# Third norm's transposes between the groups of the last projection, router in halves, and one turn of weight loads taken ahead of a wait

## The chip, the cores and the metric

The kernel runs on one core of one Trainium2 chip. The metric is device time in microseconds (us) of one execution. Beside it stands one execution under the hardware profiler, whose rows are what this text argues from; its times are counted from the first instruction of that execution.

## What is computed

One layer of a decoder trunk for 512 tokens of 1024 numbers, in float32. The change touches its third part only, which begins where the second residual sum `x` is complete:

```python
    x = x + memory_cross_attention(...)          # ends in  o @ wo
    x = x + hier_moe(rms_norm(x, ffn_norm_g), ...)

def hier_moe(h, w_coarse, b_coarse, w_fine, b_fine, w_gate, w_up, w_down):
    p_coarse = softmax(ht @ w_coarse + b_coarse)            # 4 groups
    grp = argmax(p_coarse)
    fine = (ht @ w_fine + b_fine) of the chosen group        # 4 experts of 16
    top_p, top_i = top_k(softmax(fine), 2)
    ...
    for e in range(16):
        he = silu(ht @ w_gate[e]) * (ht @ w_up[e])           # 1024 -> 512
        y = y + combine[:, e:e + 1] * (he @ w_down[e])       # 512 -> 1024
```

## The kernel before, in words

The five engines run programs of their own and meet at semaphores; each program's order is written out by hand. The tokens are four tiles of 128 (t = 0 to 3). A product of two float32 matrices is made of three matmuls: each operand is split into a rounded part (`hi`, copied by ScalarE) and the rest (`lo`, subtracted by VectorE).

**The last projection.** The piece `xo3` is the last quarter of `wo`. TensorE makes four groups of 12 matmuls (128 x 512), one for each token tile, each in a PSUM bank of its own (`ps[0]` to `ps[3]`). When a group is done, VectorE adds it to the residual in `X` (`evacuate`, counted by `evac["dve"]`).

**The third norm and the router.** Each tile of `X` is transposed by TensorE (`norm_transposes(N3 + t)`: eight transposes into two of the four banks `ps[4]` to `ps[7]`; even and odd tiles take turns, so a tile's transposes also wait until the tile two before it has been read, `ntp_lo`). ScalarE copies the halves (`norm_hi`), VectorE subtracts (`norm_lo`), and the result stands in `ahi` and `alo`. ScalarE also squares each tile (`square_last`), GpSimd makes the reciprocal root, and VectorE writes the normed tile to `H3` (`norm_last`), which SyncE stores to HBM (`h3d`); the residual goes to `xod`. The router's product (`narrow`) runs over two pairs of tiles, 16 matmuls of 256 columns for each pair (`ps[0]`, `ps[1]`); it uses the un-normed transposes, and the root is multiplied in afterwards. ScalarE copies it out (`router_out`), four small matmuls for each pair turn it back to tokens (`to_tokens`), and VectorE works out groups, experts and ranks in a long chain of small operations. TensorE idles meanwhile.

**The expert part.** Experts are worked off in turns of 96 rows. Turn 0 takes expert 0 and needs no list: its rows are picked by a matmul, and its four pieces of weights (m = 0 to 3) are multiplied in plain float32. Within it, after piece m = 0, TensorE makes the lists (`lists`), VectorE writes them (`ltok`, `lwt`, counted by `list_done`) and after them the table of experts (`etab`, counted by `route_done`), and GpSimd gathers the 96 rows of turn 1 from `h3d` with an indirect DMA (`gather`, counted by `xg_in`). Before piece m = 3 TensorE waits for these rows:

```python
                if m == 3:
                    pe.wait_ge(xg_in, 16)
                    xg_transposes()
```

From turn 1 on each turn is 72 matmuls of 512 columns, 12 transposes, and six pieces of weights of 1 MB (128 rows of 8 KB), which SyncE loads into a ring of twelve buffers. SyncE's queue is in program order: a wait in it holds all loads behind it. `used` counts the pieces that TensorE is done with (m = 0 to 3 of turn 0 are the first four), `lo_done` those that VectorE has split. SyncE loads the gate weights of expert 2 (`load_expert(wg, 2, ...)`), then waits for `route_done`, reads the number of turns and the experts' numbers from `etab`, and only then loads the pieces of turn 2 (up weights of expert 2, down of 1, gate of 3). The table's first 16 entries are the experts 0 to 15 in order.

Of the kernel before, what the change touches and what calls it, by code (L numbers as in the profile page):

```python
# [24 lines left out]
P = 128  # L25
D = 1024
KD = D // P
T = 512
NT = T // P
# [22 lines left out]
KF = FF // P  # L52
# [27 lines left out]
def build(nc, A, C, out):  # L80

    O = offsets()
    with ExitStack() as ctx:
# [513 lines left out]
        def _(sp):  # L597
# [94 lines left out]
            for m in (10, 11):  # L692
                load_expert(wg, 2, m % 2, m)

            sp.wait_ge(route_done, 1)
            pairs = sp.value_load(etab[0:1, MAXCH:MAXCH + 1], min_val=NEXP // 2 - 1, max_val=(MAXCH - 3) // 2)
            def load_turn(j, m0, loads):
                for i, (w, e) in enumerate(loads):

                    sp.wait_ge(lo_done, 6 * (j - 2) + (ND + i + 1))  # L700
                    if i < 4 and m0 == RING:
                        sp.wait_ge(used, i + 1)
                    load_expert(w, e, i % 2, m0 + i)

            def expert_of(c):
# [2 lines left out]
            def load_middle(j, m0):  # L708
                e, before, after = expert_of(j), expert_of(j - 1), expert_of(j + 1)
                load_turn(j, m0, ((wu, e), (wu, e), (wd, before), (wd, before), (wg, after), (wg, after)))  # L710

            with sp.Fori(1, pairs) as h:
                load_middle(2 * h, RING)
                load_middle(2 * h + 1, MRAW)
            load_middle(2 * pairs, RING)
            e, before = expert_of(2 * pairs + 1), expert_of(2 * pairs)
            load_turn(2 * pairs + 1, MRAW, ((wu, e), (wu, e), (wd, before), (wd, before), (wd, e), (wd, e)))

# [148 lines left out]
        def _(act):  # L867
# [37 lines left out]
            def norm_hi(q, dst, t):  # L905

                for b in range(2):
                    act.wait_ge(ntp_done, 2 * q + b + 1)
                    src = ps[4 + 2 * (q % 2) + b][:, :].rearrange("p (k t) -> p k t", k=4)
                    a.activation(dst[:, 4 * b:4 * b + 4, t * P:(t + 1) * P], src, ACT.Copy).then_inc(ntp_hi, 1)  # L910
# [303 lines left out]
            def square_last(t):  # L1214

                act.wait_ge(evac["dve"], evacs(of_piece[ND - 1][t], "dve"))
                square(N3 + t, X[:, t, :], H3[:, t, :])
# [4 lines left out]
                a.activation(rT[:, 2 * P * b:2 * P * (b + 1)], ps[b][0:2 * ROUT_W, 0:2 * P], ACT.Copy).then_inc(rT_done, 1)  # L1222

            act.wait_ge(PX.pv_done, PX.njobs)
            for t in range(3):
                square_last(t)
            for t in range(NT):
                norm_hi(N3 + t, ahi, t)
            router_out(0)
            square_last(3)  # L1230
            router_out(1)
# [98 lines left out]
        def _(dve):  # L1330
# [404 lines left out]
            def norm_last(t):  # L1735

                norm(N3 + t, X[:, t, :], H3[:, t, :])

            evacuate(ND - 1, (0, 1))
            norm_last(0)  # L1740
            evacuate(ND - 1, (2,))
            norm_last(1)
            norm_lo(N3, alo, ahi, 0)
            evacuate(ND - 1, (3,))
            for t in range(1, NT):
                norm_lo(N3 + t, alo, ahi, t)
            norm_last(2)

            R = work[:, 0:2048]
# [224 lines left out]
        def _(pe):  # L1974
            mm = nc.tensor.matmul

            def three(out_, ahi_, alo_, bhi_, blo_, first, last):

                mm(out_, ahi_, bhi_, start=first, stop=False)  # L1979
                mm(out_, ahi_, blo_, start=False, stop=False)  # L1980
                return mm(out_, alo_, bhi_, start=False, stop=last)  # L1981
# [19 lines left out]
            def dense(n, only=range(NT)):  # L2001
# [8 lines left out]
                for g in of_piece[n]:  # L2010
# [19 lines left out]
                    if kind == "H":  # L2030
                        tc = slice(idx * P, (idx + 1) * P)
                        h4, l4 = (x[:, n % SPLIT, :].rearrange("p (k n) -> p k n", k=KF) for x in (whi, wlo))
                        for k in range(KF):
                            kk = KF * c0 + k
                            ins = three(bank[:, :], xh[:, kk, tc], xl[:, kk, tc], h4[:, k, :], l4[:, k, :],
                                        kk == 0, kk == KD - 1)
                        ins.then_inc(grp_done, 1)
                        if (ORDER[n], idx) == ("xo3", 2):
                            norm_transposes(N3, X[:, 0, :])
                        continue  # L2040
                    for k in range(KD):
                        if kind == "F":
# [73 lines left out]
            norm_transposes(NX, tok[:, 0, :])  # L2116
            dense(0)
            dense(1)
            def narrow(bank, w2, n, t0, w):

                for k in range(KD):
                    x_hi, x_lo = ahi[:, k, t0:t0 + w], alo[:, k, t0:t0 + w]
                    if k == KD - 1:
                        mm(bank[0:n, 0:w], w2[:, k, 0:n], x_lo, start=False, stop=False)
                    ins = mm(bank[0:2 * n, 0:w], w2[:, k, :], x_hi, start=(k == 0), stop=(k == KD - 1))
                    if k < KD - 1:
                        mm(bank[0:n, 0:w], w2[:, k, 0:n], x_lo, start=False, stop=False)
                return ins
# [210 lines left out]
            dense(KEY["xo0"], (2, 3))  # L2339
            for n in range(KEY["xo1"], ND):  # L2340
                dense(n)
            for t in range(1, NT):
                norm_transposes(N3 + t, X[:, t, :])

            pe.wait_ge(sm_lo, 2)
            pe.wait_ge(evac["dve"], evacs(len(groups) - 1, "dve"))
            for b in range(2):
                pe.wait_ge(ntp_lo, 2 * (N3 + 2 * b + 2))
                narrow(ps[b], wrt2, ROUT_W, 2 * P * b, 2 * P).then_inc(route_mm, 1)
            for b in range(2):  # L2350
                pe.wait_ge(rT_done, b + 1)
                ins = to_tokens(ps[2], rT, fold_r, ROUT_W, range(2 * b, 2 * b + 2))
# [218 lines left out]
```

## Time and profile before

| | |
|---|---|
| time, median of 3 runs | 785.29 us (783.92 to 785.39) |
| time of the profiled execution | 785.04 us |
| span of its instructions | 783.2 us |
| TensorE busy | 750.9 us, 96% of the span |
| VectorE, ScalarE, GpSimd busy | 537.5, 456.6, 183.6 us |
| HBM traffic | 166.90 MB by DMA, 213 GB/s on average |

The span runs from the first to the last instruction; the time has 1.8 us more around it. A busy share is an average over stages: what a stage is worth is read from that stage's own rows.

### The profile page before, as it was taken

The page shows a single profiled execution, that of the slowest core. Times are in us where ns is not written, and L with a number is a line of the kernel's source. Part 1 is how long each engine was busy: PE and PEld are TensorE (multiplying, and loading weights), DVE is VectorE, ACT ScalarE, POOL GpSimd, SP SyncE. Part 2 cuts the span into 40 slices and gives each one's busy share as a digit, 9 for nine tenths or more (in the row PEclk, how much of TensorE's full clock was granted, in tenths as well). Part 3 has the DMA queues.
Part 4 walks back from the last instruction along what each step waited for, and adds up shares of the span by engine and source line. Part 5 has one row for each costly group of instructions (what it writes and reads, how often), then busy time and mean ns, then how long its engine had stood idle before and what let it go on. Part 6 is the DMA issues. An engine that isn't in the chain of part 4 may idle for free.

```text
span 783.2 us, 11553 instructions
## 1 busy us (share of the span) xinstructions
PE 750.9 (96%) x4124; PEld 581.8 (74%) x4124; DVE 537.5 (69%) x711; ACT 456.6 (58%) x665; POOL 183.6 (23%) x185
## 2 busy tenths in 40 slices
PE   4999999999999999999999969999999999999994
PEld 3978789777788889888788854677777777777763
DVE  4435369588782546632464389699989888999986
ACT  4455663387784245532442252578878878787852
POOL 3800023000000101000000010245555444555312
PEclk9999999999999999999999989999999999999998
DMA  9933531000405334532103768999999999999962
GB/s 298 228 100 125 159 96 59 1 2 2 156 8 188 135 107 151 197 113 104 54 2 107 304 236 320 392 378 382 381 369 376 379 373 369 385 382 381 383 232 107
DMA packets 61903, 166.90 MB, mean 213 GB/s; under 512 B 8224, under 2 KB 36192, under 8 KB 49576
## 3 DMA queue, kind: packets, MB, share of 16 engines
q1 hardware_dynamic: 56376, 150.69, 52.0%
q0 software_dynamic: 4480, 12.48, 6.7%
q10 hardware_dynamic: 1008, 3.21, 1.1%
q8 instruction: 25, 0.41, 0.2%
q14 instruction: 14, 0.11, 0.0%
HBM read 153.44 MB, written 12.85 MB: 212 GB/s over the span
## 4 chain that ended last, share of the span: by engine, by line
PE 90%; DVE 4%; ACT 2%; DMA 1%; issue 1%; POOL 0%; SPq 0%; POOLq 0%; ACTq 0%; DVEq 0%
PE ps L1979 23%; PE ps L1981 22%; PE ps L1980 22%; PE ps L2252 3%; PE ps L2200 3%; PE ps L2178 2%; PE ps L2450 2%; PE ps L2290 2%; PE ps L2181 1%; PE ps L2427 1%; PE ps L2111 1%; PE ps L2369 1%; DMA raw<-in_w_in 1%; PE ps L2182 1%; DVE wlo L1357 1%
## 5 line engine op out<-in xcount | busy, mean ns | idle before, releaser
L1357 DVE TENSOR_TENSOR wlo<-raw,whi 128x2048 fp32r<-128x2048 f32 x29 | 66.4, 2291 | 78.5 <-ACT whi L878 78.4
L1979 PE MATMUL ps<-whi,mhi 128*96 128x512 f32 (+1 forms) x276 | 109.8, 398 | 1.2 <-DVE mlo L1910 1.2
L1981 PE MATMUL ps<-whi,mlo 128*96 128x512 f32 (+1 forms) x276 | 108.8, 394 | 0.0
L1980 PE MATMUL ps<-wlo,mhi 128*96 128x512 f32 (+1 forms) x276 | 108.2, 392 | 0.0
L1372 DVE TENSOR_TENSOR wlo<-arena,whi 128x2048 fp32r<-128x2048 f32 x39 | 89.3, 2290 | 17.4 <-ACT whi L897 17.4
L741 POOL TENSOR_SCALAR stat<-stat 128x1 f32<-128x1 f32 x18 | 11.3, 629 | 353.2 <-ACT tok L903 206.7
L897 ACT ACTIVATE whi<-arena 128x2048 fp32r<-128x2048 f32 x39 | 74.8, 1917 | 26.8 <-PE ps L1981 26.8
L878 ACT ACTIVATE whi<-raw 128x2048 fp32r<-128x2048 f32 x29 | 55.4, 1910 | 48.5 <-PE ps L1981 48.4
L1979 PE MATMUL ps<-ahi,whi 128*128 128x512 f32 x192 | 75.6, 394 | 0.0
L1981 PE MATMUL ps<-ahi,wlo 128*128 128x512 f32 x192 | 74.8, 390 | 0.0
L1980 PE MATMUL ps<-alo,whi 128*128 128x512 f32 x192 | 74.8, 390 | 0.0
L1979 PE MATMUL ps<-whi,ahi 128*128 128x512 f32 (+1 forms) x192 | 71.2, 371 | 3.2 <-DVE alo L1391 3.2
L1981 PE MATMUL ps<-whi,alo 128*128 128x512 f32 (+1 forms) x192 | 69.0, 359 | 0.0
L1980 PE MATMUL ps<-wlo,ahi 128*128 128x512 f32 (+1 forms) x192 | 69.0, 359 | 0.0
L805 POOL TENSOR_TENSOR yidx<-ltok,zeroi 96x1 int32<-96x1 int32 x14 | 61.9, 4421 | 0.3
L1979 PEld LDWEIGHTS ps<-whi,mhi 128*96 128x96 f32 (+1 forms) x276 | 45.4, 164 | 18.6 <-issue 1.7
L1981 PEld LDWEIGHTS ps<-whi,mlo 128*96 128x96 f32 (+1 forms) x276 | 45.3, 164 | 18.3
L1980 PEld LDWEIGHTS ps<-wlo,mhi 128*96 128x96 f32 (+1 forms) x276 | 45.5, 165 | 17.7 <-issue 0.3
L1979 PE MATMUL ps<-s_hi,mhi 128*96 128x512 f32 x124 | 49.6, 400 | 0.0
L1981 PE MATMUL ps<-s_hi,mlo 128*96 128x512 f32 x124 | 48.8, 393 | 0.0
L1980 PE MATMUL ps<-s_lo,mhi 128*96 128x512 f32 x124 | 48.7, 393 | 0.0
L808 POOL TENSOR_TENSOR yw<-lwt,spare 96x1 f32<-96x1 f32 x14 | 21.9, 1567 | 102.2 <-DMA xod<-tok,yidx 102.2
(396 smaller groups left out, 1696.3 us busy)
## 6 DMA issues: line engine op xcount, KB each, us to landing
arena<-in_exp_w_gate SPq DMA_DIRECT2D x30, 1024.0 KB, 18.3
arena<-in_exp_w_up SPq DMA_DIRECT2D x17, 1024.0 KB, 18.0
raw_a<-in_exp_w_down SPq DMA_DIRECT2D x16, 1024.0 KB, 20.4
raw<-in_exp_w_up SPq DMA_DIRECT2D x15, 1024.0 KB, 18.8
arena<-in_exp_w_down SPq DMA_DIRECT2D x9, 1024.0 KB, 22.3
raw<-in_exp_w_down SPq DMA_DIRECT2D x7, 1024.0 KB, 20.7
raw<-in_w_in SPq DMA_DIRECT2D x5, 1024.0 KB, 6.8
raw<-in_w_in SPq DMA_DIRECT2D x10, 512.0 KB, 5.5
```

The lines of the kernel that those rows point to most:

```text
L805: pool.tensor_tensor(dst[0:CHUNK, :], ltok[0:CHUNK, bass.ds(c, 1)], zeroi[0:CHUNK, :], ALU.add).then_inc(steps, 1)
L808: pool.tensor_tensor(yw[0:CHUNK, :], lwt[0:CHUNK, bass.ds(c, 1)], spare[0:CHUNK, 0:1], ALU.add)\
L878: a.activation(whi[:, n % SPLIT, :], raw[:, n % RAW, :], ACT.Copy).then_inc(hi_done, 1)
L897: a.activation(moe_split(m)[0], moe_raw(m), ACT.Copy).then_inc(hi_done, 5 if m == 4 and h is None else 1)
L1357: v.tensor_tensor(wlo[:, n % SPLIT, :], raw[:, n % RAW, :], whi[:, n % SPLIT, :].bitcast(F32), ALU.subtract).then_inc(lo_done, 1)
L1372: v.tensor_tensor(lo, moe_raw(m), hi.bitcast(F32), ALU.subtract).then_inc(lo_done, 5 if m == 4 and h is None else 1)
L1979: mm(out_, ahi_, bhi_, start=first, stop=False)
L1980: mm(out_, ahi_, blo_, start=False, stop=False)
L1981: return mm(out_, alo_, bhi_, start=False, stop=last)
L2178: mm(out_, Qf[:, h, qc], Kf[:, h, 0:P * nb], start=True, stop=False)
L2200: ins = nc.tensor.transpose(ps[3 + t % 3][:, P * b:P * (b + 1)], Pr[u % len(Pr)][:, P * b:P * (b + 1)], ident[:, :])
L2252: ins = mm(bank[DH * e:DH * (e + 1), 0:P], val, pt[:, c:c + P], start=(kind == "f" and k == 0), stop=(kind != "s" and k == nb - 1))
```

## The change

On TensorE, the transposes of tiles 0 and 1 now stand behind the groups of tiles 1 and 2 of `xo3`, those of tile 2 in the middle of the group of tile 3 and those of tile 3 between the two halves of the router's first pair. Each pair of the router is cut in two halves of four of the eight `k`; the halves of the second pair wait for the halves of tile 3's `norm_lo`. ScalarE and VectorE take `square_last`, `norm_hi`, `norm_lo`, `norm_last` and `evacuate` in an order to match. On SyncE, the six loads of turn 2 stand ahead of the wait for `route_done`, with the experts' numbers written as constants, and the loop over the later turns is rolled by one turn, so that it makes the same loads as before.

```diff
@@ -692 +692 @@
             for m in (10, 11):
                 load_expert(wg, 2, m % 2, m)
 
+            for i, (w, e) in enumerate(((wu, 2), (wu, 2), (wd, 1), (wd, 1), (wg, 3), (wg, 3))):
+                sp.wait_ge(lo_done, ND + i + 1)
+                if i < 4:
+                    sp.wait_ge(used, i + 1)
+                load_expert(w, e, i % 2, RING + i)
+
             sp.wait_ge(route_done, 1)
             pairs = sp.value_load(etab[0:1, MAXCH:MAXCH + 1], min_val=NEXP // 2 - 1, max_val=(MAXCH - 3) // 2)
             def load_turn(j, m0, loads):
                 for i, (w, e) in enumerate(loads):
 
                     sp.wait_ge(lo_done, 6 * (j - 2) + (ND + i + 1))
-                    if i < 4 and m0 == RING:
-                        sp.wait_ge(used, i + 1)
                     load_expert(w, e, i % 2, m0 + i)
 
             def expert_of(c):
@@ -710 +714 @@
                 load_turn(j, m0, ((wu, e), (wu, e), (wd, before), (wd, before), (wg, after), (wg, after)))
 
             with sp.Fori(1, pairs) as h:
-                load_middle(2 * h, RING)
                 load_middle(2 * h + 1, MRAW)
-            load_middle(2 * pairs, RING)
+                load_middle(2 * h + 2, RING)
             e, before = expert_of(2 * pairs + 1), expert_of(2 * pairs)
             load_turn(2 * pairs + 1, MRAW, ((wu, e), (wu, e), (wd, before), (wd, before), (wd, e), (wd, e)))
 
@@ -1222 +1225 @@
                 a.activation(rT[:, 2 * P * b:2 * P * (b + 1)], ps[b][0:2 * ROUT_W, 0:2 * P], ACT.Copy).then_inc(rT_done, 1)
 
             act.wait_ge(PX.pv_done, PX.njobs)
-            for t in range(3):
-                square_last(t)
-            for t in range(NT):
-                norm_hi(N3 + t, ahi, t)
+            square_last(0)
+            square_last(1)
+            norm_hi(N3, ahi, 0)
+            norm_hi(N3 + 1, ahi, 1)
+            square_last(2)
+            norm_hi(N3 + 2, ahi, 2)
+            norm_hi(N3 + 3, ahi, 3)
             router_out(0)
             square_last(3)
             router_out(1)
@@ -1738 +1744 @@
 
             evacuate(ND - 1, (0, 1))
             norm_last(0)
+            norm_lo(N3, alo, ahi, 0)
             evacuate(ND - 1, (2,))
+            norm_lo(N3 + 1, alo, ahi, 1)
             norm_last(1)
-            norm_lo(N3, alo, ahi, 0)
             evacuate(ND - 1, (3,))
-            for t in range(1, NT):
-                norm_lo(N3 + t, alo, ahi, t)
+            norm_lo(N3 + 2, alo, ahi, 2)
+            norm_lo(N3 + 3, alo, ahi, 3)
             norm_last(2)
 
             R = work[:, 0:2048]
@@ -2032 +2039 @@
                         h4, l4 = (x[:, n % SPLIT, :].rearrange("p (k n) -> p k n", k=KF) for x in (whi, wlo))
                         for k in range(KF):
                             kk = KF * c0 + k
+                            if (ORDER[n], idx, k) == ("xo3", NT - 1, KF // 2):
+                                norm_transposes(N3 + 2, X[:, 2, :])
                             ins = three(bank[:, :], xh[:, kk, tc], xl[:, kk, tc], h4[:, k, :], l4[:, k, :],
                                         kk == 0, kk == KD - 1)
                         ins.then_inc(grp_done, 1)
-                        if (ORDER[n], idx) == ("xo3", 2):
-                            norm_transposes(N3, X[:, 0, :])
+                        if ORDER[n] == "xo3" and 0 < idx < NT - 1:
+                            norm_transposes(N3 + idx - 1, X[:, idx - 1, :])
                         continue
                     for k in range(KD):
                         if kind == "F":
@@ -2116 +2125 @@
             norm_transposes(NX, tok[:, 0, :])
             dense(0)
             dense(1)
-            def narrow(bank, w2, n, t0, w):
-
-                for k in range(KD):
+            def narrow(bank, w2, n, t0, w, ks=range(KD)):
+
+                for k in ks:
                     x_hi, x_lo = ahi[:, k, t0:t0 + w], alo[:, k, t0:t0 + w]
                     if k == KD - 1:
                         mm(bank[0:n, 0:w], w2[:, k, 0:n], x_lo, start=False, stop=False)
@@ -2339 +2348 @@
             dense(KEY["xo0"], (2, 3))
             for n in range(KEY["xo1"], ND):
                 dense(n)
-            for t in range(1, NT):
-                norm_transposes(N3 + t, X[:, t, :])
-
             pe.wait_ge(sm_lo, 2)
-            pe.wait_ge(evac["dve"], evacs(len(groups) - 1, "dve"))
+            pe.wait_ge(evac["dve"], evacs(of_piece[ND - 1][1], "dve"))
+            pe.wait_ge(ntp_lo, 2 * (N3 + 2))
+            narrow(ps[0], wrt2, ROUT_W, 0, 2 * P, range(KF))
+            norm_transposes(N3 + 3, X[:, 3, :])
+            narrow(ps[0], wrt2, ROUT_W, 0, 2 * P, range(KF, KD)).then_inc(route_mm, 1)
             for b in range(2):
-                pe.wait_ge(ntp_lo, 2 * (N3 + 2 * b + 2))
-                narrow(ps[b], wrt2, ROUT_W, 2 * P * b, 2 * P).then_inc(route_mm, 1)
+                pe.wait_ge(ntp_lo, 2 * (N3 + NT) + b - 1)
+                ins = narrow(ps[1], wrt2, ROUT_W, 2 * P, 2 * P, range(KF * b, KF * b + KF))
+            ins.then_inc(route_mm, 1)
             for b in range(2):
                 pe.wait_ge(rT_done, b + 1)
                 ins = to_tokens(ps[2], rT, fold_r, ROUT_W, range(2 * b, 2 * b + 2))
```

On TensorE, around the last group of `xo3` (the 12 matmuls on `ahi` and `alo` with `whi` and `wlo`), the transposes are the rows on `ident,arena`, and the router's matmuls those on `wrt`. Before:

```order
L1979 MATMUL ps<-whi,ahi 128x512
L1980 MATMUL ps<-wlo,ahi 128x512
L1981 MATMUL ps<-whi,alo 128x512
L2111 MATMUL ps<-ident,arena 128x128 x24
L2125 MATMUL ps<-ahi,wrt 40x256
L2127 MATMUL ps<-alo,wrt 20x256
```

And in the change, from the middle of that group to the middle of the router's first pair:

```order
L1988 MATMUL ps<-whi,alo 128x512
L2120 MATMUL ps<-ident,arena 128x128 x8
L1986 MATMUL ps<-whi,ahi 128x512
...
L1988 MATMUL ps<-whi,alo 128x512
L2134 MATMUL ps<-ahi,wrt 40x256
L2136 MATMUL ps<-alo,wrt 20x256
...
L2120 MATMUL ps<-ident,arena 128x128 x8
L2134 MATMUL ps<-ahi,wrt 40x256
```

The 24 transposes that stood in one row behind the group are spread: 8 ahead of the last group, 8 in its middle, 8 inside the router's first pair.

On VectorE at the same place, rows on `ps,arena` are `evacuate`, rows on `gbc` are `norm_last`, and rows on `alo` are `norm_lo` (two to a tile). Before:

```order
L1499 TENSOR_TENSOR arena<-ps,arena 128x512 x2
L1384 SCALAR_TENSOR_TENSOR arena<-arena,stat,gbc 128x128x8
L1499 TENSOR_TENSOR arena<-ps,arena 128x512
L1384 SCALAR_TENSOR_TENSOR arena<-arena,stat,gbc 128x128x8
L1391 TENSOR_TENSOR alo<-ps,ahi 128x4x128 x2
L1499 TENSOR_TENSOR arena<-ps,arena 128x512
L1391 TENSOR_TENSOR alo<-ps,ahi 128x4x128 x6
L1384 SCALAR_TENSOR_TENSOR arena<-arena,stat,gbc 128x128x8
```

In the change:

```order
L1505 TENSOR_TENSOR arena<-ps,arena 128x512 x2
L1390 SCALAR_TENSOR_TENSOR arena<-arena,stat,gbc 128x128x8
L1397 TENSOR_TENSOR alo<-ps,ahi 128x4x128 x2
L1505 TENSOR_TENSOR arena<-ps,arena 128x512
L1397 TENSOR_TENSOR alo<-ps,ahi 128x4x128 x2
L1390 SCALAR_TENSOR_TENSOR arena<-arena,stat,gbc 128x128x8
L1505 TENSOR_TENSOR arena<-ps,arena 128x512
L1397 TENSOR_TENSOR alo<-ps,ahi 128x4x128 x4
L1390 SCALAR_TENSOR_TENSOR arena<-arena,stat,gbc 128x128x8
```

Two tiles' `norm_lo` now stand ahead of the last `evacuate`, where one stood before.

On SyncE, from the gate weights of expert 2 on (`moe_piece_used` is `used`; the branch opens the loop). Before:

```order
L661 DMA arena<-in_exp_w_gate 128x2048 [waits h3_out3,h3_out2,pick_mm,h3_out1,h3_out0]
L661 DMA arena<-in_exp_w_gate 128x2048
L696 TENSOR_LOAD etab [waits route_done]
L696 ISA x2
L712 UNCONDITIONAL_BRANCH
...
L661 ISA [waits moe_piece_used,lo_done]
L661 DMA raw<-in_exp_w_up 128x2048
```

In the change:

```order
L661 DMA arena<-in_exp_w_gate 128x2048 [waits h3_out3,h3_out2,pick_mm,h3_out1,h3_out0]
L661 DMA arena<-in_exp_w_gate 128x2048
L661 DMA raw<-in_exp_w_up 128x2048 [waits moe_piece_used,lo_done] x2
L661 DMA raw<-in_exp_w_down 128x2048 [waits moe_piece_used,lo_done]
L661 DMA arena<-in_exp_w_down 128x2048 [waits moe_piece_used,lo_done]
L661 DMA arena<-in_exp_w_gate 128x2048 [waits lo_done] x2
L702 TENSOR_LOAD etab [waits route_done]
```

The six loads now come straight behind the gate weights, and what is left ahead of the first two are their own waits for `used` and `lo_done`.

## Rows read from the trace of the kernel before

**Rows 1.** Page, the chain that ended last, shares of the span by engine.

```profile
PE 90%; DVE 4%; ACT 2%; DMA 1%; issue 1%; POOL 0%; SPq 0%; POOLq 0%; ACTq 0%; DVEq 0%
```

**Rows 2.** Timeline of TensorE: start, length, line, tiles; in brackets idle before, releaser.

```profile
452.52 1.91 PE L2111 MATMUL ps<-ident,arena 128*128 128x128 f32 x16
455.22 1.06 PE L2111 MATMUL ps<-ident,arena 128*128 128x128 f32 x8 [0.79 <-DVE alo L1391]
456.04 0.36 PE L2125 MATMUL ps<-ahi,wrt 128*40 128x256 f32 x1
...
459.76 0.28 PE L2125 MATMUL ps<-ahi,wrt 128*40 128x256 f32 x1
...
466.11 0.43 PE L2359 MATMUL ps<-work,bfc 128*128 128x16 bf16 x10 [4.99 <-DVE work L1792]
```

**Rows 3.** Timelines of VectorE and, last row, ScalarE over the same stretch.

```profile
449.71 2.12 DVE L1384 SCALAR_TENSOR_TENSOR arena<-arena,stat,gbc 128x1024 f32<-128x1024 f32 x1
...
452.86 0.68 DVE L1499 TENSOR_TENSOR arena<-ps,arena 128x512 f32<-128x512 f32 x1
...
456.52 1.29 DVE L1391 TENSOR_TENSOR alo<-ps,ahi 128x512 fp32r<-128x512 f32 x2 [0.24 <-ACT ahi L910]
...
461.16 0.24 DVE L1759 TENSOR_TENSOR work<-ps,stat 128x80 f32<-128x80 f32 x1 [1.33 <-PE ps L2132]
...
455.89 1.08 ACT L910 ACTIVATE ahi<-ps 128x512 fp32r<-128x512 f32 x2 [0.67 <-PE ps L2111]
```

**Rows 4.** Timelines of TensorE and, last row, its weight loads, turn 0.

```profile
482.06 7.04 PE L2450 MATMUL ps<-raw,tok 128*96 128x512 f32 x16
489.05 0.85 PE L2427 MATMUL ps<-ident,tok 96*128 96x96 f32 x8
489.01 0.70 PEld L2427 LDWEIGHTS ps<-ident,tok 96*128 96x128 f32 x8 [0.77 <-issue]
```

**Rows 5.** Timeline of GpSimd: the gathers of turns 1 and 2.

```profile
483.74 1.05 POOL L816 DMA_INDIRECT tok<-h3d,ltok  x1 [0.68 <-issue]
490.68 0.92 POOL L816 DMA_INDIRECT tok<-h3d,ltok  x1 [5.89 <-PE ps L2427]
```

**Rows 6.** DMA issues, median us to landing: first gather, second gather, all later ones.

```profile
tok<-h3d,ltok POOLq DMA_INDIRECT x1, 5.2
tok<-h3d,ltok POOLq DMA_INDIRECT x1, 9.8
tok<-h3d,xidx POOLq DMA_INDIRECT x13, 8.7
```

**Rows 7.** Timelines of SyncE's DMA issues and of VectorE (split of piece 4; `route_done`).

```profile
477.89 0.81 SPq L661 DMA_DIRECT2D arena<-in_exp_w_gate  x2
487.83 1.03 SPq L661 DMA_DIRECT2D raw<-in_exp_w_up  x2
479.70 2.29 DVE L1372 TENSOR_TENSOR wlo<-arena,whi 128x2048 fp32r<-128x2048 f32 x1
484.48 0.15 DVE L1893 TENSOR_SCALAR etab<-work 128x1 int32<-128x1 f32 x1
```

**Rows 8.** Stretches: busy us of each engine, TensorE clock, DMA share, GB/s.

```profile
480.00:485.00 5.00, 5.00 (x26) 2.68 (x25) 4.40 (x13) 1.48 (x1) 1.16 (x2) 1.00 0.91 370
485.00:488.50 3.50, 3.50 (x9) 1.30 (x8) 3.46 (x3) 1.88 (x2) 0.00 (x0) 1.00 0.42 138
505.00:755.00 250.00, 250.00 (x1188) 177.79 (x1187) 225.35 (x142) 199.92 (x170) 128.93 (x99) 1.00 1.00 372
```

**Rows 9.** Stretches, same columns, around TensorE's idle time behind the router.

```profile
461.10:465.10 4.00, 0.02 (x1) 0.00 (x0) 3.39 (x17) 3.06 (x3) 0.00 (x0) 1.00 0.55 217
465.10:466.10 1.00, 0.00 (x0) 0.00 (x0) 0.90 (x6) 0.00 (x0) 0.00 (x0) 0.50 0.89 156
467.50:470.00 2.50, 2.50 (x3) 0.92 (x4) 2.50 (x6) 0.00 (x0) 0.00 (x0) 0.50 1.01 426
470.00:472.00 2.00, 2.00 (x4) 0.71 (x3) 1.63 (x12) 0.00 (x0) 0.00 (x0) 0.52 1.03 410
```

## The prediction, made before the changed kernel was run

> **What bounds the kernel now.** I read the page's chain first: TensorE holds 90% of it [rows 1]. Then I looked for the places where TensorE isn't the bound. From turn 1 of the experts on there is none: in 250 us of the expert loop it is busy for 250, while the DMA engines are full [rows 8]. So a load that comes earlier there gains nothing by itself; only a load that came too late would show, and none does. What the change can move lies between the last projection and turn 1: the timeline of TensorE around the router [rows 2], those of VectorE and ScalarE beside it [rows 3], and the end of turn 0, where TensorE needs the rows that GpSimd gathers [rows 4, 5].
>
> The reader is to see two things. Behind the last group of `xo3` TensorE waits for VectorE inside the transposes. And at the end of turn 0 the gather has no slack at all: it is issued at 483.74 and lands 5.2 us later [rows 5, 6], at 488.94, and TensorE's transposes of these rows start at 489.05. Their weight load sat idle for 0.77 us ahead of it [rows 4], so the 16 matmul passes before it were just used up when the rows came. Any later landing goes straight into TensorE's path.
>
> **The change, part by part. Transposes and router.** From 452.52, where the last group ends, to the last router matmul at 459.76 plus 0.12 are 7.36 us. The work in it: three sets of eight transposes of 0.82 (455.22 to 456.04) are 2.46, and 32 router matmuls of 0.12 (31 steps from 456.04 to 459.76) are 3.84, together 6.30 [rows 2]. The rest, 1.06, is waiting, 0.79 of it in one row. The change adds and removes no instruction here, so 1.06 is the most it can gain.
>
> How much of it stays? Two more sets of transposes stand ahead of the group's end, which comes at 452.52 + 1.64 = 454.16. VectorE started on that group 0.34 after its end [rows 2, 3]; so `evacuate` of tile 3 runs from 454.50 to 455.18, if VectorE is free. From tile 2's evacuation (over at 449.71) to tile 3's (452.86) there were 3.15 us, and one more set of transposes makes that 3.97; VectorE now has to do `norm_lo` (1.29) and `norm_last` (2.12) of tile 1 in it, 3.41 [rows 3]. It fits with about half a us for waiting on ScalarE's copies (1.08 for a tile). Meanwhile the first half of the router's first pair hides the wait: 8 x 0.12 = 0.96, to 455.12. Without that cover tile 3's transposes would stall for 1 us. They run from about 455.2 to 456.0, the next half to 457.0. VectorE has finished `norm_lo` of tile 2 by 455.18 + 1.29 = 456.5 and the first half of tile 3 by 457.1; TensorE then goes on to about 459.05. That is 0.8 us sooner than 459.88. Bounds: 0, if VectorE is late for tile 3, and 1.06.
>
> Behind it stands the logits' chain on VectorE (from 461.16 [rows 3]), for which TensorE waits 4.99 us [rows 2]. It is moved as a whole, so 0.8 us go through to the ranks, the lists and the gather's issue.
>
> **Turn 2's loads.** Before, SyncE sat behind `route_done` (484.48) and the reading of the table, and issued nothing between 477.89 and 487.83 [rows 7]. Now the first load waits only for the split of piece 4 (over at 479.70 + 2.29 = 481.99) and for the first piece of turn 0, which is used up before 482.06; the second waits for the second piece, half way through the 16 passes, at 485.5 [rows 4, 7]. With the 0.8 taken off, the two go out at about 481.2 and 484.7, some 6 and 3 us earlier than their rows show. The other four wait for the third and fourth piece as before and hardly move. TensorE waits for none of the six, so the direct gain is nothing.
>
> The cost is on the queue they share with the gather. The DMA engines were at 0.91 until 485 with the gate loads, then at 0.42 until 488.5 [rows 8]: the gather had them nearly to itself in those 3.5 us because SyncE was held. Two loads of 1.05 MB take 2.8 us each at 372 GB/s [rows 8], and they now fill just this hole. What a gather costs beside full queues the trace shows 14 times: 9.8 us for the second one, 8.7 for the median of the 13 later ones [rows 6]. I take 8.7. The low end for this unknown is 5.2 (not delayed), the high end 9.8.
>
> **The sum.** Gather issued at 483.74 - 0.80 = 482.94, landed at 491.64, transposes at 491.75 instead of 489.05: 2.7 us later. TensorE would be ready at 488.25, so it stands still for 3.5 us. Behind it everything on TensorE shifts by 2.7, since its path is closed from there. The profiled execution took 785.04 us (0.25 below the median of the runs): 785.04 + 2.70 = 787.7.
>
> The Trainium skill's page "DMA: Bandwidth & Descriptors", section "Queues, rings and completion order", says that each DMA engine takes turns between the queues it has work for, a packet from one, then one from the next. By that rule alone a full neighbour costs the gather only its turns. That would be the second rival below; the 8.7 and 9.8 of the rows say that a gather under load loses more than turns, most likely because its packets also queue behind what an engine has already taken in.
>
> **The rivals.**
>
> The gather only shares. Its 96 rows of 4 KB take turns with load rows of 8 KB: 0.79 MB go between, 2.1 us at 372 GB/s [rows 8], so 7.3 us to landing, at 490.24, and 785.04 + 490.35 - 489.05 = 786.3. For it: only two loads are near, not a ring's worth of them. Against it: the second gather of the trace also had only a few loads in front of it (two went out from 487.83 on [rows 7], after a stretch at 0.42) and took 9.8.
>
> The gather isn't delayed. If its packets start before the new loads have reached the engines, or these come later than I work out, it lands 5.2 after its issue, TensorE finds the rows, and the 0.8 stay: 784.2, not slower. The point from which this decides is a landing by 488.25. For it: nothing in the trace has a gather with one load just ahead. Against it: the first load goes out 1.7 us before the gather.
>
> The clock falls. TensorE stood idle from 461.10; the granted clock was 1.00 up to 465.10, then 0.50, its lower level of 1.2 GHz, and still 0.50 and 0.52 while it worked from 467.5 to 472 [rows 9]. These 4.5 us at half speed cost 1.25 + 0.96 = 2.2. There it took 4.0 us of idling; my stall is 3.5. If the fall comes in this stall as well, 787.7 + 2.2 = 789.9. For it: with the gather's high end (9.8) the stall is 4.6. Against it: at 8.7 it is shorter than the one idle stretch that shows a fall.
>
> The router gains nothing (VectorE late): 0.8 more than the forecast, 788.5; and the shared case would be 787.1. I count these into the others.
>
> **How the numbers follow.** Forecast 0.55 (787.7, own range 787.0 to 788.9: landing times of 8.0 to 9.8); shared 0.16 (786.3); not delayed 0.14 (784.2); clock 0.12 (789.9); anything else 0.03. The three runs lie 1.5 us apart, so no change can be told from one under about 0.2%, 1.6 us: faster is below 783.7, slower above 786.9. Slower: most of the forecast (0.47), all of the clock's, a little of the shared case: 0.60. Faster needs the undelayed gather and luck: 0.08. Same: 0.32. The range reaches from the undelayed gather to the fallen clock, 784.2 to 789.9.
>
> **What would show it.** Router: the idle time ahead of tile 3's transposes gone or under 0.2, VectorE's first logits row near 460.4. Loads: the up weights of expert 2 issued near 481.2 and 484.7, DMA share near 1 from 485 to 488.5. Gather: 8 to 9 us to landing, and TensorE idle for some 3.5 us ahead of its transposes of the gathered rows, with the clock at 1.00 behind it. The prediction is wrong if that gather still lands within about 6 us, or if some other wait (a load of turn 0 or 1, a list) has already held TensorE there.

## The result, and the profile after

The changed kernel takes 788.49 us, the median of 7 runs (786.52 to 789.51), beside 785.25 us for 7 runs of the kernel before (783.68 to 785.74): 1.0044 times as long, with a 95% interval of 1.0035 to 1.0053. The forecast was 787.7 us, with a range of 784.2 to 789.9. The profiled execution of the changed kernel took 786.52 us, which is also the fastest of its seven; three more profiled executions of it are among the experiments. The chain of waits (page, shares of the span by engine) has 1 point less of TensorE than [rows 1], and DMA in its place:

```profile
PE 89%; DVE 4%; DMA 2%; ACT 2%; issue 1%; POOL 0%; SPq 0%; POOLq 0%; ACTq 0%; DVEq 0%
```

The same chain, listed in order of time around the first gather of the changed kernel (start, length, what):

```profile
482.81 0.67 issue
483.49 6.90 DMA tok<-h3d,ltok
490.38 0.14 issue
490.52 0.85 PE ps L2438 x8
491.37 3.44 PE ps L2461 x8
```

The gather itself is a link now. It lands 6.90 us after its issue, where [rows 6] had 5.2. The timeline of TensorE shows both places that the change touches. L2120 are the third norm's transposes, L2134 the router's matmuls, L2141 the folding behind them, L2370 the first work behind the logits' chain, L2461 the plain passes of turn 0, L2438 the transposes of the gathered rows; L1986 and L1987 are the products of split operands, at 452.90 those of `xo3`'s last group, at 494.24 and 494.88 the first two matmuls of turn 1:

```profile
452.11 1.04 PE L2120 MATMUL ps<-ident,arena 128*128 128x128 f32 x8
452.90 0.47 PE L1986 MATMUL ps<-whi,ahi 128*128 128x512 f32 x1
453.22 0.39 PE L1987 MATMUL ps<-wlo,ahi 128*128 128x512 f32 x1
...
454.37 0.28 PE L2134 MATMUL ps<-ahi,wrt 128*40 128x256 f32 x1
...
455.31 1.09 PE L2120 MATMUL ps<-ident,arena 128*128 128x128 f32 x8
...
459.15 0.28 PE L2134 MATMUL ps<-ahi,wrt 128*40 128x256 f32 x1
459.36 1.16 PE L2141 MATMUL ps<-fold_r,work 40*128 40x20 f32 x8
465.51 0.43 PE L2370 MATMUL ps<-work,bfc 128*128 128x16 bf16 x10 [4.99 <-DVE work L1799]
...
490.52 0.85 PE L2438 MATMUL ps<-ident,tok 96*128 96x96 f32 x8 [1.67 <-DMA tok<-h3d,ltok]
491.21 3.60 PE L2461 MATMUL ps<-arena,tok 128*96 128x512 f32 x8
494.24 0.79 PE L1986 MATMUL ps<-whi,mhi 128*96 128x512 f32 x1
494.88 0.39 PE L1987 MATMUL ps<-wlo,mhi 128*96 128x512 f32 x1
```

No idle time stands ahead of tile 3's transposes any more (455.31), where [rows 2] had 0.79 us in one row. But 1.67 us stand ahead of the transposes of the gathered rows, which had none in [rows 4]. VectorE's timeline has the answering rows, the evacuation of the last group and the first row of the logits:

```profile
454.56 0.69 DVE L1505 TENSOR_TENSOR arena<-ps,arena 128x512 f32<-128x512 f32 x1 [0.16 <-PE ps L1988]
460.56 0.24 DVE L1766 TENSOR_TENSOR work<-ps,stat 128x80 f32<-128x80 f32 x1 [0.67 <-PE ps L2141]
```

SyncE's timeline shows the two loads of turn 2 that now go early (a row of two: the first at 481.39, the second at 485.5, where 4.43 less its own 0.33 ends), ahead of 487.83 in [rows 7]:

```profile
481.39 4.43 SPq L661 DMA_DIRECT2D raw<-in_exp_w_up  x2
```

And the table of stretches (busy us of each engine, TensorE clock, DMA share, GB/s) shows the hole of [rows 8] filled, 0.42 before and 1.01 now, and the expert loop as it was:

```profile
485.00:488.50 3.50, 3.50 (x9) 1.14 (x7) 3.50 (x2) 1.87 (x2) 0.00 (x0) 1.00 1.01 365
505.00:755.00 250.00, 250.00 (x1189) 178.30 (x1188) 225.84 (x142) 200.36 (x170) 128.16 (x99) 1.00 1.00 371
```

**Where the time went.** In the kernel before, turn 1's second matmul starts at 493.40 (timeline of TensorE before):

```profile
493.40 0.39 PE L1980 MATMUL ps<-wlo,mhi 128*96 128x512 f32 x1
```

In the changed kernel it starts at 494.88, 1.48 us later. The time differs by 786.52 - 785.04 = 1.48. So nothing behind turn 1's start adds or gives back anything in this execution, and the table below shows that this holds for all profiled executions.

### The profile page after: what moved, and what is told of

Read it like the earlier page. It is cut to its first block, busy times and chain, and to the rows that moved or that the text cites. A ratio compares the mean times of both kernels' runs of the same rounds, so it can differ in the third digit from the quotient of the medians.

```text
span 784.6 us, 11501 instructions
## 1 busy us (share of the span) xinstructions
PE 751.4 (96%) x4124; PEld 582.3 (74%) x4124; DVE 537.3 (68%) x711; ACT 456.5 (58%) x665; POOL 184.5 (24%) x185
## 4 chain that ended last, share of the span: by engine, by line
PE 89%; DVE 4%; DMA 2%; ACT 2%; issue 1%; POOL 0%; SPq 0%; POOLq 0%; ACTq 0%; DVEq 0%
PE ps L1986 23%; PE ps L1988 22%; PE ps L1987 22%; PE ps L2261 3%; PE ps L2209 3%; PE ps L2187 2%; PE ps L2299 2%; PE ps L2190 1%; PE ps L2120 1%; PE ps L2438 1%; PE ps L2380 1%; DMA raw<-in_w_in 1%; PE ps L2191 1%; DMA tok<-h3d,ltok 1%; PE ps L2461 1%
## 5 line engine op out<-in xcount | busy, mean ns | idle before, releaser
L1986 PE MATMUL ps<-whi,mhi 128*96 128x512 f32 (+1 forms) x276 | 109.9, 398 | 1.2 <-DVE mlo L1917 1.2
L1987 PE MATMUL ps<-wlo,mhi 128*96 128x512 f32 (+1 forms) x276 | 108.3, 392 | 0.0
L744 POOL TENSOR_SCALAR stat<-stat 128x1 f32<-128x1 f32 x18 | 13.0, 724 | 354.2 <-ACT tok L906 209.6
L1986 PE MATMUL ps<-ahi,whi 128*128 128x512 f32 x192 | 75.7, 394 | 0.0
L1987 PE MATMUL ps<-alo,whi 128*128 128x512 f32 x192 | 74.9, 390 | 0.0
L1986 PE MATMUL ps<-whi,ahi 128*128 128x512 f32 (+1 forms) x192 | 71.5, 372 | 3.4 <-DVE alo L1397 3.4
L1987 PE MATMUL ps<-wlo,ahi 128*128 128x512 f32 (+1 forms) x192 | 69.0, 360 | 0.0
L1986 PEld LDWEIGHTS ps<-whi,mhi 128*96 128x96 f32 (+1 forms) x276 | 45.5, 165 | 18.4 <-issue 1.7
L1987 PEld LDWEIGHTS ps<-wlo,mhi 128*96 128x96 f32 (+1 forms) x276 | 45.6, 165 | 17.6 <-issue 0.3
L1986 PE MATMUL ps<-s_hi,mhi 128*96 128x512 f32 x124 | 49.6, 400 | 0.0
L1987 PE MATMUL ps<-s_lo,mhi 128*96 128x512 f32 x124 | 48.7, 393 | 0.0
```

## The experiments

Two theories stood against each other. **Gather:** the early loads delay the first gather, which has no slack, and all of the loss is TensorE waiting for it. **Others:** the loss comes from the new order of the router, or from the loads themselves (their order in the queue, a later turn short of weights), and the late gather is only what the profile happens to name. The table has, for each profiled execution, the issue of the first gather, its landing after that, TensorE's wait for it, when the granted clock fell to 0.50 in this wait or behind it, the start of turn 1's second matmul less 493.40, and the execution's time less 785.04.

| | issue | landing | wait | clock 0.50 | turn 1 | time |
|---|---|---|---|---|---|---|
| the change | 483.49 | 6.9 | 1.67 | no | +1.48 | +1.48 |
| e6, the same | 482.92 | 9.6 | 4.34 | from 491.61 | +6.44 | +6.36 |
| e9, the same | 482.33 | 8.3 | 3.07 | from 490.88 | +3.39 | +3.36 |
| e10, the same | 483.20 | 7.3 | 2.05 | from 492.14 | +3.26 | +3.20 |
| e1 | 482.13 | 4.6 | 0 | no | -1.75 | -1.75 |
| e2 | 483.58 | 9.6 | 4.38 | from 492.18 | +7.07 | +7.05 |
| e3 | 483.11 | 5.1 | 0 | no | -0.65 | -0.67 |
| e4 | 483.06 | 6.9 | 1.70 | no | +1.08 | +1.05 |
| e5 | 483.79 | 5.4 | 0.16 | no | +0.27 | +0.25 |
| e7 | 483.77 | 9.3 | 4.05 | from 492.70 | +7.27 | +7.20 |
| e8 | 482.28 | 8.6 | 1.60 | no | +0.23 | +0.23 |

The last two columns agree to 0.08 us in all eleven. So the whole effect, in whichever kernel, is made ahead of turn 1. Executions also differ by over 1 us in when they reach the router, though the code ahead of it is the same (the evacuation at the end of tile 0's group begins at 442.85 in e1, 443.73 before, 444.16 in e7). That is in both columns; where so little matters, the timed runs decide.

**e1: the router's part alone.** SyncE's loads stay where they were (the loop over the later turns too, which is left out here):

```diff
-            for i, (w, e) in enumerate(((wu, 2), (wu, 2), (wd, 1), (wd, 1), (wg, 3), (wg, 3))):
-                sp.wait_ge(lo_done, ND + i + 1)
-                if i < 4:
-                    sp.wait_ge(used, i + 1)
-                load_expert(w, e, i % 2, RING + i)
...
```

> Only the transposes and the router halves are changed; the loads of turn 2 stay behind the expert list, as before. Theory A (the change's loss is the first gather, held up by the two early loads): the gather lands some 5 to 6 us after its issue, TensorE waits for it by less than 0.5 us, and the time is 0.3 to 0.8 us below the kernel before, 784.4 to 785.0. Rival B (the router's new order costs something itself, by a wait or by the clock behind it): 1 us or more above the kernel before, with the idle time in the router's rows or a longer stretch at half clock behind them.

Measured: 783.88 us (783.14 to 785.19, 11 runs) beside 784.94 (27 runs), ratio 0.9991 (0.9982 to 1.0000). The loss is gone, and the transposes of the gathered rows follow with no idle time (timeline of TensorE):

```profile
487.32 0.82 PE L2435 MATMUL ps<-ident,tok 96*128 96x96 f32 x8
```

**e2: the loads alone.** Router, transposes and norm are as in the kernel before, the six loads early. Against the kernel before:

```diff
+            for i, (w, e) in enumerate(((wu, 2), (wu, 2), (wd, 1), (wd, 1), (wg, 3), (wg, 3))):
+                sp.wait_ge(lo_done, ND + i + 1)
+                if i < 4:
+                    sp.wait_ge(used, i + 1)
+                load_expert(w, e, i % 2, RING + i)
...
             with sp.Fori(1, pairs) as h:
-                load_middle(2 * h, RING)
                 load_middle(2 * h + 1, MRAW)
-            load_middle(2 * pairs, RING)
+                load_middle(2 * h + 2, RING)
```

> Only the loads of turn 2 are taken ahead of the expert list; transposes and router as before. Theory A: the whole loss is here and a little more than in the full change, since the router gives nothing back: gather 7 to 9 us to landing, TensorE idle for 2 to 4 us ahead of its transposes, 788 to 789.5 us. Rival B: no more than 0.5 us above the kernel before.

Measured: 791.09 us (790.08 to 792.09, 5 runs), ratio 1.0077 (1.0063 to 1.0090). The loads carry the whole loss, and without the router's part it is larger, by more than the 0.65 us that the router gains (below) and beyond the 788 to 789.5 us that were expected. The profiled execution has the late landing of 9.6 and a fall of the clock, which the expectation left out. The timeline of TensorE:

```profile
493.32 1.51 PE L2430 MATMUL ps<-ident,tok 96*128 96x96 f32 x8 [4.38 <-DMA tok<-h3d,ltok]
```

The eight transposes take 1.51 us here and 0.85 in the change: the clock is at 0.50 when they run.

**e3: the loads behind the gather.** The six loads stand where the change puts them, but SyncE waits for the gather's landing first:

```diff
+            sp.wait_ge(xg_in, 16)
             for i, (w, e) in enumerate(((wu, 2), (wu, 2), (wd, 1), (wd, 1), (wg, 3), (wg, 3))):
```

> The full change, but the first of the six loads waits until the first gather has landed; they still don't wait for the expert list. Theory A: the gather lands 5 to 6 us after its issue, the loss is gone, and the router's 0.6 us stay: 784.4 to 785.1. If instead the loss came from the other things in this edit (the loop rolled by one turn, six loads in other places of the program), 788 and more, as the full change.

Measured: 783.93 us (782.62 to 785.15, 11 runs), ratio 0.9987 (0.9978 to 0.9996). Everything else of the change is there, the loads' place in the program too, and the loss is gone. The loads go out at 488.27, later than in the kernel before (487.83 [rows 7]), and nothing waits for them: they had slack, as the prediction read from the expert loop [rows 8]. TensorE's timeline:

```profile
488.39 0.85 PE L2439 MATMUL ps<-ident,tok 96*128 96x96 f32 x8
```

**e4: only the first load early**, about 2 us ahead of the gather's issue; the second waits for its landing.

```diff
             for i, (w, e) in enumerate(((wu, 2), (wu, 2), (wd, 1), (wd, 1), (wg, 3), (wg, 3))):
...
+                if i == 1:
+                    sp.wait_ge(xg_in, 16)
```

> The full change, but of the six loads only the first goes out early; the second waits for the gather's landing. If what holds the gather up is what the engines have already taken in when it is issued (the first load alone fills that), landing stays at 7 to 9 us and the time at 787.5 to 788.5. If the gather only takes turns with loads that run beside it, half of the load is gone and so is about half of the delay: landing near 6, time near 786.

Measured: 786.79 us (785.50 to 788.44, 11 runs), ratio 1.0029 (1.0020 to 1.0038). One load of 1 MB ahead of the gather is enough for most of the loss. The time lies between the two that were expected, and a landing of 6.9 does not tell them apart either; the packets below do.

**e5: only the second load early**, which goes out 2.0 us behind the gather's issue (485.81 against 483.79).

```diff
-            for i, (w, e) in enumerate(((wu, 2), (wu, 2), (wd, 1), (wd, 1), (wg, 3), (wg, 3))):
+            turn2 = ((wu, 2), (wu, 2), (wd, 1), (wd, 1), (wg, 3), (wg, 3))
+            for i in (1, 0, 2, 3, 4, 5):
+                w, e = turn2[i]
...
+                if i == 0:
+                    sp.wait_ge(xg_in, 16)
```

> The full change, but of the six loads only the second goes out early, some 2 us behind the gather's issue; the first waits for the gather's landing. If what costs is the load that is already queued when the gather is issued, this one costs little: first rows of the gather within 2 us of its issue, landing 5 to 6 us, 784 to 785 us. If what costs is any load beside the gather, as with one early load ahead of it: landing near 6.9, 786 to 787 us.

Measured: 784.48 us (783.08 to 785.76, 12 runs) beside 784.18 (23 runs), ratio 1.0001 (0.9993 to 1.0010). The gather lands after 5.4 us and TensorE waits 0.16. So a load of the same size costs little behind the gather's issue. Against e3's 0.9987, on another chip, some 0.1% is missing, and what took it stays open. What delays the gather's beginning is a load that was issued ahead of it.

That can be seen in the packets. The DMA view of the 3 us from the gather's issue on, queue by queue (packets, MB, share of 16 engines): q0 is GpSimd's, which carries the gather's rows, q1 carries SyncE's loads. First the kernel before, from 483.74 to 486.74:

```profile
q0 software_dynamic: 82, 0.33, 34.4%
q1 hardware_dynamic: 67, 0.42, 34.2%
```

e5, from 483.79 to 486.79:

```profile
q0 software_dynamic: 75, 0.30, 39.9%
q1 hardware_dynamic: 76, 0.49, 39.1%
```

These loads are the end of the earlier ones. The load issued at 485.81 has hardly begun while most of the gather runs, as the 2 us from 485.79 to 487.79 show, so e5 doesn't say what a load right beside the gather would cost:

```profile
q0 software_dynamic: 97, 0.33, 53.3%
q1 hardware_dynamic: 10, 0.08, 24.2%
```

e4, from 483.06 to 486.06:

```profile
q1 hardware_dynamic: 171, 1.27, 100.1%
```

And the change, from 483.49 to 486.49:

```profile
q1 hardware_dynamic: 166, 1.23, 99.7%
```

With a load ahead there is no row for q0 at all: not one of the gather's packets runs in these 3 us, where 82 of 112 had run before. This is the same in e2, e6, e7, e8, e9 and e10. The trace's packets show the first of the gather's 1.7 to 1.8 us after its issue in the four executions without a load ahead, and 3.3 to 4.2 us after it in the eight with one. In the change nearly all of them run in the next 3 us, from 486.49 to 489.49, when the loads have thinned out:

```profile
q1 hardware_dynamic: 83, 0.55, 60.0%
q0 software_dynamic: 107, 0.39, 43.4%
```

The Trainium skill (page "DMA: Bandwidth & Descriptors", section "Queues, rings and completion order") has each engine take a whole packet from one queue before it goes on to the next, and 9 to 17 descriptors (entries of a transfer's list) in a typical packet. The prediction's sharing rival took every row for a turn of its own. By such turns there would be about as many rows of the gather as of the load from the start, and the gather would land after 7.3 us; these runs show the opposite for the first 3 us, and it took 6.9 to 9.6. Turns of larger packets would hold it back for longer. Where a packet in the skill's sense ends, whether the gather stands behind what the engines have already taken in, or whether its list of rows comes later, no view here shows.

**e7: two loads ahead of the gather** instead of one (481.77 and 482.14), a third behind it at 485.78.

```diff
-            for i, (w, e) in enumerate(((wu, 2), (wu, 2), (wd, 1), (wd, 1), (wg, 3), (wg, 3))):
+            turn2 = ((wu, 2), (wu, 2), (wd, 1), (wd, 1), (wg, 3), (wg, 3))
+            for i in (0, 4, 1, 2, 3, 5):
+                w, e = turn2[i]
```

> The full change, with the fifth of the six loads put second, so that two loads instead of one are out ahead of the gather, and three in all. If the gather waits behind everything that was issued before it, its first rows come 2.8 us later still and it lands at 9.5 to 12, 790 us or more. If it waits only behind a fixed depth that one load already fills, as under full load in the later turns, its landing is 8 to 9.8 at most, 788 to 790 us.

Measured: 791.39 us (790.24 to 792.33, 5 runs), ratio 1.0089 (1.0075 to 1.0103). The time is the one expected for a gather behind everything in front, the landing the one expected for a fixed depth: 9.3 us, within what the change itself shows (6.9 to 9.6). Another megabyte in front, 2.8 us at the rate of [rows 8], does not come on top as a whole: the first of the gather's packets runs 4.2 us after its issue, against 3.3 to 4.1 in the four executions of the change. From then on it runs beside the loads; DMA view from 486.77 to 489.77, the second 3 us from its issue on:

```profile
q1 hardware_dynamic: 128, 0.92, 80.6%
q0 software_dynamic: 53, 0.22, 21.3%
```

**e8: the rows needed later.** The change, with the wait for the gather and the transposes moved into the middle of the last plain piece, so that TensorE has four more matmul passes to do before it needs the rows:

```diff
             for m in range(4):
-                if m == 3:
-                    pe.wait_ge(xg_in, 16)
-                    xg_transposes()
...
+                    if m == 3 and kk == 2:
+                        pe.wait_ge(xg_in, 16)
+                        xg_transposes()
```

> The full change, but TensorE waits for the gathered rows half way through the fourth piece of turn 0 instead of ahead of it, 1.7 us later. If the loss is TensorE's wait at this place, the wait shrinks by 1.7 us; of that some 0.5 comes back, since the copies of the rows have only half a piece to hide behind: 786.5 to 787.5. If the loss is somewhere else, the time stays at 788.5.

Measured: 785.27 us (784.36 to 785.94, 11 runs), ratio 1.0011 (1.0002 to 1.0020). With the loads early and the gather as late as ever (8.6 us), most of the loss is gone, because TensorE has work for a part of the delay (timeline):

```profile
487.48 1.88 PE L2461 MATMUL ps<-arena,tok 128*96 128x512 f32 x4
490.96 0.88 PE L2438 MATMUL ps<-ident,tok 96*128 96x96 f32 x8 [1.60 <-DMA tok<-h3d,ltok]
```

Against the change (ratio 1.0044) it gained 0.33%, 2.6 us, more than the four passes in the row of 1.88 and than the expected 786.5 to 787.5 allow. A shorter wait probably also spares the fall of the clock, which the expectation left out and this execution doesn't show.

**e6, e9, e10: the change again**, profiled three more times, to see how far one execution stands for the kernel. There is no edit.

> The full change once more, for a second profile of it. If the gather's landing differs from execution to execution, it lands at another time than 6.9 us here, and the time moves with it: 786.5 with 6.9, 788.2 with 8.7. If landing is again 6.9, the spread of the change's runs (786.5 to 789.5) must come from the clock.

> The full change a third time, for another pair of landing and time. Two pairs are known: 6.9 us with 786.5 and the clock at 1.00 behind the wait, 9.6 us with 791.4 and the clock at half behind it. If landing and clock explain the spread, a landing near 7 gives 786.5 to 787, one near 8.7 with the clock held 788.5, one above 9 with the clock fallen 790 to 791.5.

> The full change a fourth time, as the one before: a landing near 7 gives 786.5 to 787, one near 8.7 with the clock held 788.5, one above 9 with the clock fallen 790 to 791.5. A time that doesn't fit its landing and clock would leave the spread unexplained.

Measured: 791.40, 788.40 and 788.24 us; the first lies 1.9 us above the slowest of the seven timed runs. On the chip of the last two the kernel before took 787.60 in its one execution, over 1.8 us more than in any other, and no trace of it shows why. So only their traces are used, not that comparison. The same program's gather lands after 6.9, 9.6, 8.3 or 7.3 us, and TensorE waits 1.67, 4.34, 3.07 or 2.05. With the three longer waits the granted clock drops to 0.50, its lower level of 1.2 GHz: 1.0 us before the longest ends, 0.13 us behind the next, 1.53 us behind the shortest. So e10, with 7.3 to landing, missed the 786.5 to 787 that its expectation gave for a landing near 7, and e9 came near the 788.5 of its expectation with the clock fallen, not held. The table of stretches for e6 (the wait up to the fall of the clock, the stretch at half clock with the rest of the wait in it, and behind it):

```profile
488.29:491.61 3.32, 0.00 (x0) 0.00 (x0) 0.59 (x1) 0.00 (x0) 0.00 (x0) 1.00 0.99 297
491.61:498.44 6.83, 5.81 (x14) 2.99 (x15) 1.12 (x2) 0.98 (x2) 1.13 (x2) 0.50 0.62 235
498.44:502.00 3.56, 3.56 (x14) 2.07 (x14) 1.07 (x1) 0.00 (x0) 0.00 (x0) 1.00 0.32 77
```

and for e10 (from the end of its wait on):

```profile
490.61:492.14 1.53, 1.53 (x10) 1.01 (x11) 0.46 (x1) 0.87 (x2) 0.00 (x0) 1.00 1.02 418
492.14:495.55 3.41, 3.41 (x5) 1.13 (x4) 0.57 (x2) 0.00 (x0) 1.13 (x2) 0.50 0.90 335
```

Work at half clock loses half of its time: 5.81 / 2 = 2.9 us in e6 and 3.41 / 2 = 1.7 in e10. With the later start of the transposes (492.63 and 490.61 against 489.05 [rows 4], that is 3.58 and 1.56) the sums are 6.5 and 3.3; measured were 6.36 and 3.20.

## Why the prediction was right, step by step

**The sign and its cause were right.** The early loads gain nothing, fill the hole in the DMA engines, delay a gather without slack, and TensorE stands still. e1 and e3 take the delay away in two ways and both lose the loss; e2 keeps the delay alone and keeps the loss; e8 keeps the delay and gives TensorE something to do. The loads went out at 481.39 and 485.5 against a forecast of 481.2 and 484.7.

**The gather's landing** was put at 8.7, with bounds of 5.2 and 9.8, after the later gathers of the loop. Four executions show 6.9 to 9.6, with 8.7 a little above their middle. The four share the same code and the same order of issues, so no single number is right. They differ more at the end of the gather than at its beginning: 6 us after its issue, 5 of its 112 packets are left in the change and 20 in e6, where they run beside the loads until it lands (DMA view, 488.92 to 492.55):

```profile
q1 hardware_dynamic: 158, 1.16, 93.3%
q0 software_dynamic: 20, 0.07, 5.7%
```

In the four and in e2 and e8, which have the same loads early, the landing is 6.9 and 7.3 where the first load went out 2.1 and 2.0 us ahead of the gather, and 8.3 to 9.6 where it went out 1.6 to 1.8 us ahead. No run singles out the cause.

**The clock was the mis-sized step.** The prediction kept it as a rival with 0.12, because the one fall in the trace of before came after 4.0 us of idling [rows 9] and the stall was put at 3.5. Waits of 2.05 and 3.07 us were enough in e10 and e9. So forecast and rival were not two cases: in e10 and e9 the transposes start later by less than forecast (1.56 and 1.70 against 2.7) and the clock adds 1.7. Their 788.24 and 788.40 lie nearest to the median of 788.49, 0.8 above the forecast: its 2.7 us were nearly right in size, but with terms that partly stood in for each other, a landing that was too long for a clock that was left out. To that extent the nearness of the time is luck; the path of the loss is not.

**The router** gained 0.65, where 0.8 was forecast. The evacuation that ends tile 0's group stands in VectorE's timelines, before and now:

```profile
443.73 0.69 DVE L1499 TENSOR_TENSOR arena<-ps,arena 128x512 f32<-128x512 f32 x1 [9.37 <-PE ps L1981]
443.78 0.69 DVE L1505 TENSOR_TENSOR arena<-ps,arena 128x512 f32<-128x512 f32 x1 [9.37 <-PE ps L1988]
```

From there to the first row of the logits it is 461.16 - 443.73 = 17.43 us before and 460.56 - 443.78 = 16.78 now; e2, with the old router, has 17.41, and e1, e3 and e4 have 16.77 to 16.80. The waiting is all gone, as the missing idle times show. What was mis-sized is where the transposes went: a set in the middle of a group was costed at 0.82, but the matmul behind it needs 0.32 instead of 0.23 to the next one (452.90 to 453.22 above), and with two sets the router starts at 454.37 instead of 454.16. In the timed runs e1 is 1.06 us of median below the kernel before and e3 1.01: these two are the best versions here, by about 0.1%, with intervals that reach 1.0000 and 0.9996.

The prediction also let the router's gain go through to the gather's issue as a whole. In the change's first profile only 0.25 of it arrives (483.49 against 483.74). Behind the router the clock stays at 0.50 for 10.2 us there (the last row of this document) and for 6.83 before, where TensorE does less work at half clock, 4.97 us instead of 5.65; the difference costs 0.34:

```profile
465.10:471.93 6.83, 4.97 (x20) 2.05 (x21) 5.79 (x23) 0.20 (x1) 0.00 (x0) 0.50 0.96 361
```

Both lengths occur in six of the twelve profiled executions each. With the longer one the gather is issued 22.8 to 23.0 us behind the first row of the logits, with the shorter one 22.5 to 22.6.

**The rivals.** "Not delayed" is out: in none of the eight profiled executions with a load ahead of the gather did it land within 6 us. "Only shares" named times that did occur (7.3 us to landing in e10, 786.3 against 786.52), but not by turns of single rows, as the empty q0 shows. One reading beside it was short: ahead of the second gather of the kernel before not two loads had gone out, but a third as well, at 489.32.

## What to carry to other kernels

A load that is moved earlier has to be priced against the transfers that run in the gap it fills, however much slack it has itself: look for a small gather that is issued behind it and ask what waits for that. The slack of such a gather is read at its consumer: no idle time there and a weight load that was just waiting means none. Where the load must be early, put it behind the gather's landing (e3) or some 2 us behind its issue (e5, as fast as the kernel before, but without the router's gain), or give the consumer other work first (e8); a program order that only makes the load wait for less is not a gain by itself.

## What was not expected of the hardware

A gather issued about 2 us behind a 1 MB load gets no packet through for 3 us, although both have queues of their own; with the load issued 2 us behind the gather, 75 of its packets run in the same time, before the load's own have properly begun. The granted clock can fall when TensorE is already at work again: in e10 1.53 us behind a wait of 2.05. Behind the router it fell in the changed kernel's first profile at 461.80, some 1.3 us into an idle time that began about 460.5, where [rows 9] show it 4.0 us into it, and it stayed low through 10.2 us:

```profile
461.80:472.00 10.20, 5.65 (x20) 2.26 (x21) 8.66 (x38) 1.96 (x3) 0.00 (x0) 0.50 0.79 303
```

In e6 the idle time of the same place, the same 4.99 us long, brought the fall at 464.30. How far into a pause the clock falls is therefore not given by the pause alone, in these traces.
